# New order of the input-projection blocks, and three kinds of them in whole fp32, in a hybrid decoder layer

## The diff under test

The blocks come in another order: before kv, gk, gq, gv, aq, gk, gq, gv, cc, cx, cb, gz, gz; after gk, gv, kv, gk, gq, aq, gv, gq, cc, cx, cb, gz, gz. gq, cc and cx are no longer split: their own 64 tokens are multiplied as in aq, and the 32 tokens before them (the halo) by a second fp32 product per row block, four row blocks to four quarters of a bank, summed when the block is transposed. The slots over late_landing and w_hi open at chunk 56. Loads of two chunks begin at chunk 24 in place of 16. ScalarE and VectorE now do the side work of a chunk ahead of its split from chunk 8 to the end of the splits (before only in chunks 8 to 31). The two GDN groups start at chunks 49 and 80 in place of 38 and 74, and span 30 and 44 chunks in place of 30 and 50; their SiLUs are placed one by one.

```diff
-FIRST_PAIR, LAST_PAIRS = 16, 6
+FIRST_PAIR, LAST_PAIRS = 24, 6
...
-    return [("kv", at_k),
-            ("gk", gd_k), ("gq", gd_q), ("gv", gd_v),
-            ("aq", at_q),
-            ("gk", gd_k + NB), ("gq", gd_q + NB), ("gv", gd_v + NB),
+    return [("gk", gd_k), ("gv", gd_v), ("kv", at_k),
+            ("gk", gd_k + NB), ("gq", gd_q), ("aq", at_q),
+            ("gv", gd_v + NB), ("gq", gd_q + NB),
             ("cc", conv_w), ("cx", 2 * conv_w), ("cb", 0),
             ("gz", gd_z), ("gz", gd_z + NB)]
...
-    TAIL_END = 10 * (D // P // KPC)
+    TAIL_END = 7 * (D // P // KPC)
...
+    HALOED = ("gq", "cc", "cx")
+    HALO, QTR = 32, P // 4
...
-    EARLY = 4 * CPB
-    SPLIT = [c for c in range(AT_CB * CPB) if c // CPB != AT_AQ]
-    SPLIT_AT = {c: c - AHEAD for c in SPLIT}
-    SPLIT_AT.update({A_Q + n: CPB * AT_AQ + 2 + 2 * n for n in range(AHEAD)})
-    C_SPARE = CPB * AT_Z
+    SPLIT = [c for c in range(AT_CC * CPB) if BLOCKS[c // CPB][0] in WHOLE]
+    SPLIT_AT = {c: c - AHEAD - (c // CPB == AT_V1) for c in SPLIT}
+    C_SPARE = CPB * (AT_Z + 1)
...
-    GDN_SPAN = [30, 50]
-    GDN_START = [4 * CPB + 6, 8 * CPB + 10]
-    SILU_AT = [4 * CPB + 2, 8 * CPB + 5]
-    SQ_AT = SILU_AT[1] + 1
+    GDN_SPAN = [30, 44]
+    GDN_START = [6 * CPB + 1, 10 * CPB]
+    SILU_AT = {44: SILU, 45: 0, 46: 1, 47: 2, 48: 3, 49: LN_EXP, 68: SILU, 69: 4, 70: 5, 71: LN_EXP}
+    Q_SQ_AT = [49, 71]
+    SQ_AT = 72
...
-        h_own = sb("h_own", [P, KT, OWN])
+        h_late = sb("h_late", [P, KT, HALO + OWN])
+        h_own = h_late[:, :, HALO:]
...
+                if c >= TAIL_END and RING <= SLOTS[c] < RING + LATE:
+                    sp.wait_ge(h_own_ready, 1)
...
-                if c < CPB or c >= EARLY:
+                if c < CPB:
                     for o in splits_at(c):
                         hi_of(o)
...
                 side_work(c)
-                if CPB <= c < EARLY:
+                if c >= CPB:
                     for o in splits_at(c):
                         hi_of(o)
...
+            def halo_quarter(c, j, k, bank):
+                rows = slice(k % 4 * QTR, (k % 4 + 1) * QTR)
+                return pe.matmul(tiles(bank, CT)[rows], h_late[:, k, 0:HALO], raw(c)[:, j * CT:(j + 1) * CT],
+                                 start=k < 4, stop=k >= KT - 4)
...
-                    if kind in FOLDED:
-                        ins = own_half(c, h_own[:, k], j, main[:, b % 2, 1], i == 0, i == CPB - 1)
-                    else:
-                        for m in range(MT) if kind in WHOLE else (1,):
-                            ins = three(c, m, b, k, j)
-                ins.then_inc(chunk_done, 1)
+                    ins = own_half(c, h_own[:, KPC * i + j], j, main[:, b % 2, 1], i == 0, i == CPB - 1)
+                if kind in FOLDED:
+                    ins.then_inc(chunk_done, 1)
+                elif i % 2:
+                    for o in (c - 1, c):
+                        for j in range(KPC):
+                            ins = halo_quarter(o, j, KPC * (o % CPB) + j, main[:, b % 2, 0])
+                        ins.then_inc(chunk_done, 1)
...
                     for t in range(CT):
-                        ins = pe.transpose(ps[:, t * P:(t + 1) * P], tok[:, 1, t * P:(t + 1) * P], ident[:])
+                        pe.matmul(ps[:, (t + 1) * P - OWN:(t + 1) * P], tok[:, 1, t * P:(t + 1) * P], fold[:],
+                                  start=True, stop=True)
+                        ins = pe.matmul(ps[:, t * P + HALO:t * P + OWN], tok[:, 0, t * P:(t + 1) * P], fold4[:],
+                                        start=True, stop=True)
```

More of the change, by code:

```diff
@@ L105, in build @@
     NBLK = len(BLOCKS)
-    AT_KV, AT_AQ, AT_CC, AT_CX, AT_CB, AT_Z = 0, 4, 8, 9, 10, 11
-    CONV_BLOCKS = [1, 2, 3, 5, 6, 7]
+    AT_KV, AT_AQ, AT_CC, AT_CX, AT_CB, AT_Z = 2, 5, 8, 9, 10, 11
+    CONV_BLOCKS = [0, 1, 3, 4, 6, 7]
+    CONV_GROUP = [0, 0, 1, 0, 1, 1]
+    AT_V1 = 6
     WHOLE = ("kv", "gk", "gv")
     FOLDED = ("aq", "cb", "gz")
+    HALOED = ("gq", "cc", "cx")
+    HALO, QTR = 32, P // 4
     OW = CT * OWN
@@ L126, in down_at @@
         return up_at(f + 1) + CPB if f < FB - 1 else CHUNKS - NHB * CPG
-    KV_LATE = 3
-    A_KV = CPB + 1 + KV_LATE
+    FIRST_LATE = 3
+    A_KV = CPB * (AT_KV + 1) + 1
     A_Q = CPB * (AT_AQ + 1)
     LEVELS = 7
-    EARLY = 4 * CPB
-    SPLIT = [c for c in range(AT_CB * CPB) if c // CPB != AT_AQ]
-    SPLIT_AT = {c: c - AHEAD for c in SPLIT}
-    SPLIT_AT.update({A_Q + n: CPB * AT_AQ + 2 + 2 * n for n in range(AHEAD)})
-    C_SPARE = CPB * AT_Z
+    SPLIT = [c for c in range(AT_CC * CPB) if BLOCKS[c // CPB][0] in WHOLE]
+    SPLIT_AT = {c: c - AHEAD - (c // CPB == AT_V1) for c in SPLIT}
+    C_SPARE = CPB * (AT_Z + 1)
     SLOTS, PRIOR = slots_of(CHUNKS, TAIL_END, C_SPARE)
     GDN_STEPS = 30
-    GDN_SPAN = [30, 50]
-    GDN_START = [4 * CPB + 6, 8 * CPB + 10]
-    SILU_AT = [4 * CPB + 2, 8 * CPB + 5]
-    SQ_AT = SILU_AT[1] + 1
+    GDN_SPAN = [30, 44]
[3 more added lines that the diff above has]
+    SQ_AT = 72
     A_ROWS = A_KV + 8
-    ROWS_AT = [A_ROWS + 4, GDN_START[1] - 12]
-    DECAY_AT = [ROWS_AT[0] + 3, ROWS_AT[1] + 3]
-    DECAYED_AT = [DECAY_AT[0] + 3, GDN_START[1] + 3]
+    ROWS_AT = [A_ROWS + 4, GDN_START[0] + 24]
+    DECAY_AT = [GDN_START[0] + 1, GDN_START[0] + 27]
+    DECAYED_AT = [GDN_START[0] + 4, GDN_START[1] + 3]
     A_HEADS = GDN_START[0] + 9
@@ L219, in build @@
         buf += [x_sb[:, i // 2, (i % 2) * 2 * NB:(i % 2 + 1) * 2 * NB] for i in range(4)]
-        half = [sb(f"half{i}", [P, NB]) for i in range(6)]
+        half = [sb(f"half{i}", [P, NB if i != 2 else OW]) for i in range(6)]
         x_own = x_sb[:, 0, 0:KT * OWN].rearrange("p (k t) -> p k t", k=KT)
@@ L225, in build @@
         x1 = gdn_k[1][:].rearrange("p c s -> p (c s)").rearrange("p (k t) -> p k t", k=KT)
-        h2 = h_own
+        h2 = h_late[:].rearrange("p k t -> p (k t)")[:, 0:KT * OWN].rearrange("p (k t) -> p k t", k=KT)
         hid = mix[:, 0:2 * CT].rearrange("p (b c) t -> p b c t", b=2)
@@ L232, in build @@
         fold = sb("fold", [P, OWN])
-        own_twice = sb("own_twice", [P, P])
+        fold4 = sb("fold4", [P, HALO])
+        own_twice = half[3][:, 0:P]
+        halo_fourfold = half[3][:, P:2 * P]
         ones = sb("ones", [P, P])
@@ L252, in build @@
         rstd_own = sb("rstd_own", [P, 1])
+        rstd_halo = sb("rstd_halo", [P, 1])
         rstd2 = sb("rstd2", [P, 1])
@@ L349, in turn_block_at @@
         def turn_block_at(b):
+            if b == 0:
+                return after(b) + 1 + FIRST_LATE
             if b == AT_KV:
-                return after(b) + 3 + KV_LATE
+                return after(b) + 3
             return after(b) + (1 if b < AT_CC else 0)
@@ L380, in tap @@
             first = {"gq": 0, "gk": HG, "gv": 2 * HG}[BLOCKS[b][0]]
-            return k * GC_TILES + first + CT * (CONV_BLOCKS.index(b) // 3) + t
+            return k * GC_TILES + first + CT * CONV_GROUP[CONV_BLOCKS.index(b)] + t
         def conv_dst(b):
-            i = CONV_BLOCKS.index(b) // 3
+            i = CONV_GROUP[CONV_BLOCKS.index(b)]
             return {"gk": gdn_k[i], "gq": gdn_q[i], "gv": gdn_v}[BLOCKS[b][0]]
@@ L414, in raw @@
             t = slots(c, 1)[:, 0]
-            if c < CPB:
+            if c // CPB == AT_KV:
                 return t[:, :, 0:KVW + BA]
@@ L423, in width @@
         def width(c):
-            return KVW + BA if c < CPB else NB
+            return KVW + BA if c // CPB == AT_KV else NB
         block = ctx.enter_context(nc.Block())
@@ L449, in _ @@
                     sp.wait_ge(att_o, 2)
-                if c < CPB:
-                    sp.dma_start(raw(c), w_kv[c].rearrange("p (j n) -> p j n", j=KPC)).then_inc(
+                if c >= TAIL_END and RING <= SLOTS[c] < RING + LATE:
+                    sp.wait_ge(h_own_ready, 1)
+                if c // CPB == AT_KV:
+                    sp.dma_start(raw(c), w_kv[c - AT_KV * CPB].rearrange("p (j n) -> p j n", j=KPC)).then_inc(
                         raw_loaded[u % FLYING], 16)
@@ L454, in _ @@
                     n, size = len(LOADS[u]), P * KPC * NB
-                    source = weights[(c - CPB) * size:(c - CPB + n) * size]
+                    first = c - CPB * (c // CPB > AT_KV)
+                    source = weights[first * size:(first + n) * size]
                     sp.dma_start(slots(c, n).rearrange("p u j n -> p (u j n)"), source.rearrange("(p x) -> p x", p=P)).then_inc(
@@ L543, in _ @@
                     pool.wait_ge(h_lo_ready, CPB)
-                    pool.tensor_tensor(h_own[:], h_hi[:, :, S - OWN:S].bitcast(F32), h_lo[:, :, S - OWN:S].bitcast(F32),
+                    pool.tensor_tensor(h_late[:], h_hi[:, :, S - OWN - HALO:S].bitcast(F32),
+                                       h_lo[:, :, S - OWN - HALO:S].bitcast(F32),
                                        ALU.add).then_inc(h_own_ready, 1)
@@ L548, in _ @@
                         decay(i)
```

(100 more changed lines are left out.)

## What the kernel has to compute

```python
h    = rms_norm(x, norm1_g)                      # x: (1, 256, 2048) fp32
proj = h @ w_in                                  # D_IN columns, split into:
(cb, cc, cx, aq, ak, av, gq, gk, gv, gz, gb, ga) = jnp.split(proj, split_points, axis=-1)
yc = rms_norm(cb * causal_conv3(cc * cx))        # 512 columns, 4 groups
ya = rms_norm(sliding_window_attention(aq, ak, av))   # 8 heads of 64, window 128
qkv = silu(causal_conv4(concat(gq, gk, gv)))     # 3 x 1024 columns
o  = gated_delta_rule(*split(qkv), gb, ga)       # 8 heads of 128
yg = rms_norm(o) * silu(gz)
x  = x + concat(yc, ya, yg) @ w_out              # 2048 x 2048
x  = x + relu(rms_norm(x) @ w_up)**2 @ w_down    # 2048 x 8192 x 2048
```

## Where the time went without the edit

| | |
|---|---|
| time, median of 3 (lowest to highest) | 614.24 us (612.14 to 616.18) |
| span of the profiled execution, slowest core | 610.4 us |
| spans of the 8 cores | 602.4 to 610.4 us |
| TensorE matmul busy | 503.7 us (83%) |
| VectorE, ScalarE, GpSimd busy | 207.9, 170.3, 67.3 us |
| moved by DMA | 175.64 MB, mean 288 GB/s |
| chain of waits that ended last: DMA, TensorE, VectorE, ScalarE | 62%, 21%, 8%, 4% |

### Profiler output for the unedited kernel

One profiled execution on the slowest core, in us unless ns is written; L12 is line 12 of the kernel. 1 busy time (PEld: TensorE's weight loads), 2 busy tenths in 40 slices (PEclk: granted clock), 3 DMA queues, 4 the chain that ended last, 5 costly groups with the idle time before them and its releaser, 6 DMA issues.

```text
span 610.4 us, 6339 instructions; the slowest of 8 cores (602.4 to 610.4 us)
## 1 busy us (share of the span) xinstructions
PE 503.7 (83%) x2478; PEld 280.6 (46%) x2478; DVE 207.9 (34%) x322; ACT 170.3 (28%) x278; POOL 67.3 (11%) x90
## 2 busy tenths in 40 slices
PE   4999799898899979999999987666676767667677
PEld 4787584787688856555444322221222212222123
DVE  4886954577976695543203000000000000000000
ACT  5946335824443774133012100000000000000001
POOL 1398231002100300210000000000000000000000
PEclk9989799899999989999999998999999999999999
DMA  8999697644433667999999999999999999999995
GB/s 247 331 330 325 214 245 262 207 137 139 140 137 116 230 238 258 319 334 337 348 345 335 311 343 347 345 341 336 324 345 337 346 344 330 338 345 345 340 346 172
DMA packets 28174, 175.64 MB, mean 288 GB/s; under 512 B 3024, under 2 KB 5616, under 8 KB 8560
## 3 DMA queue, kind: packets, MB, share of 16 engines
q1 hardware_dynamic: 27088, 172.37, 83.5%
q10 hardware_dynamic: 1056, 2.86, 2.1%
HBM read 174.94 MB, written 0.28 MB: 287 GB/s over the span
## 4 chain that ended last, share of the span: by engine, by line
DMA 62%; PE 21%; DVE 8%; ACT 4%; issue 2%; POOL 1%; SPq 0%; ACTq 0%; DVEq 0%; POOLq 0%
DMA landing<-in_weights 28%; DMA late_landing<-in_weights 13%; DMA hi_landing<-in_weights 11%; DMA spare_landing<-in_weights 7%; PE main L1161 5%; PE main L1163 5%; PE main L1162 5%; DVE ring L844 3%; DMA buf<-in_x_t 2%; DVE gdn_k L996 2%; ACT w_hi L568 1%; DMA landing<-in_w_kv 1%; POOL x_sb L496 1%; DVE gdn_v L996 1%; PE side L1380 1%
## 5 line engine op out<-in xcount | busy, mean ns | idle before, releaser
L1161 PE MATMUL main<-w_hi,h_hi 128*128 128x512 f32 (+1 forms) x224 | 92.9, 415 | 19.8 <-DVE ring L842 9.8
L844 DVE TENSOR_TENSOR ring<-landing,w_hi 128x1024 fp32r<-128x1024 f32 x64 | 87.9, 1385 | 37.1 <-ACT w_hi L568 36.8
L886 DVE TENSOR_TENSOR mix<-q_sq 128x256 f32<-128x256 f32 x16 | 6.8, 425 | 260.6 <-ACT q_sq L767 260.6
L1163 PE MATMUL main<-w_hi,h_lo 128*128 128x512 f32 (+1 forms) x224 | 87.8, 392 | 0.0
L1162 PE MATMUL main<-ring,h_hi 128*128 128x512 f32 (+1 forms) x224 | 87.5, 391 | 0.0
L568 ACT ACTIVATE w_hi<-landing 128x1024 fp32r<-128x1024 f32 x64 | 65.7, 1053 | 12.4 <-DVE half L940 7.7
L1168 PE MATMUL side<-landing,h_own 128*64 128x512 f32 x200 | 47.9, 602 | 23.8 <-DMA landing<-in_weights 23.8
L774 ACT ACTIVATE tok<-side,rstd 128x512 f32<-128x512 f32 x16 | 11.0, 687 | 197.4 <-PE side L1168 197.4
L1168 PE MATMUL main<-landing,mix 128*64 128x512 f32 x232 | 55.5, 601 | 11.2 <-DMA landing<-in_weights 11.0
L1161 PEld LDWEIGHTS main<-w_hi,h_hi 128*128 128x128 f32 x224 | 44.5, 199 | 32.8 <-DVE ring L844 12.2
L1168 PE MATMUL side<-late_landing,h_own 128*64 128x512 f32 x144 | 36.1, 629 | 15.8 <-DMA late_landing<-in_weights 15.8
(11 more groups left out here) (245 smaller groups left out, 524.2 us busy)
## 6 DMA issues: line engine op xcount, KB each, us to landing
landing<-in_weights SPq DMA_DIRECT2D x95, 1024.0 KB, 15.1
late_landing<-in_weights SPq DMA_DIRECT2D x28, 1024.0 KB, 15.4
hi_landing<-in_weights SPq DMA_DIRECT2D x18, 1024.0 KB, 15.7
spare_landing<-in_weights SPq DMA_DIRECT2D x12, 1024.0 KB, 15.6
landing<-in_weights SPq DMA_DIRECT2D x8, 512.0 KB, 7.3
hi_landing<-in_weights SPq DMA_DIRECT2D x6, 512.0 KB, 10.2
landing<-in_w_kv SPq DMA_DIRECT2D x8, 272.0 KB, 9.1
buf<-in_x_t SPq DMA_DIRECT2D x4, 512.0 KB, 8.6
```

Source lines behind the costliest of these rows:

```text
L844: dve.tensor_tensor(low(c), raw(c), high(c).bitcast(F32), ALU.subtract).then_inc(lo_ready, 1)
L886: dve.tensor_tensor(hid[:, f % 2], relu, relu, ALU.mult).then_inc(hid_ready, 1)
L1161: pe.matmul(o, hi, w_h, start=k == 0, stop=False)
L1163: return pe.matmul(o, lo, w_h, start=False, stop=k == KT - 1)
```

## On the chip

Change in run time: -4.3%.

| | before | changed |
|---|---|---|
| time, median | 614.92 us | 586.18 us (584.11 to 591.28) |
| ratio, 95% interval | | 0.957 (0.951 to 0.963) |
| a second chip: time, ratio | 618.2 us | 584.95 us, 0.947 (0.943 to 0.951) |
| span of the profiled execution, slowest core | 610.4 us | 582.4 us |
| TensorE, VectorE, ScalarE busy | 503.7, 207.9, 170.3 us | 514.6, 168.3, 142.4 us |

What follows compares the result with a forecast made beforehand. Bound first by TensorE freeing ring slots, then by the weight stream at 337 GB/s. Chunk 56 near 155 us, 391 us of streaming, 6 us tail, 6 us unhidden GDN chain and 4 us from span to time gave 562 us, range 549 to 582.

Steps and rivals of the forecast that it cites:

- an unsplit block saves TensorE nothing: In gq, cc and cx blocks, whole fp32 with the halo adding 0.45 to 0.9 us a chunk gains TensorE nothing.
- the stream waits for slots: From 120 to 160 us of the kernel before, the 18-chunk ring is full; the stream falls to 108 to 156 GB/s.
- 56 chunks are done near 155 us: In the changed kernel, TensorE was to end chunk 56 near 155 us, when w_hi, h_hi and h_lo come free.
- 119 us of products from 9 us on and 30% more: Up to chunk 56: 119 us of TensorE products from about 9 us; waits, side products and clock dips had added about 30%.
- The ring of 32 must hide the GDN chain over chunks 56 to 80: Over chunks 56 to 80 the enlarged ring hides the GDN chain, with 6 us allowed for what it doesn't.
- The sum: After chunk 56: 254 chunks x 1.54 = 391 us, plus a 6 us tail, give 552 us.
- the 337 GB/s named beside it: From about 240 us to the end the weight stream runs at this limit, 1.54 us per 0.52 MB chunk.
- chunk 80 of the kernel before at 250 us: Kernel before: fitted 250 us for chunk 80, then 230 chunks x 1.54 = 354 us and 6 us tail, 610.
- the forecast span of 558: Whole changed kernel: 552 us plus 6 us the ring doesn't hide; 4 us between span and time make 562.
- The rival: Halo at 0.9 us a chunk (+14 us TensorE), side work starving all-token blocks: near 625 us; slower by over 1%, 0.04.

## Review

### Why the forecast had the direction and the mechanism, and missed the size

The forecast was 562 us, 549 to 582; the changed kernel took 586.2 us against 614.9 before (585.0 against 618.2 on a second chip). The ring is the set of buffers in SBUF that the weights stream into in chunks of 0.52 MB; the halo is the 32 tokens ahead of a core's own 64; a GDN group is the chain of 30 steps of the gated delta rule for four heads, placed beside the chunks.

**The main cause of the gain.** 14 slots of the ring (7.3 MB) open when TensorE has done 56 chunks in place of 80, in a stretch where TensorE needs about 3 us a chunk and a chunk streams in 1.54. With only that put back to 80 chunks the kernel took 598.6 us, where a version with the slots at 56 took 580.6 on the same chip: 18.0 us. (That version differs from the changed kernel only in doing the splits of eight chunks ahead of the side work, which is worth nothing: 585.0 against 585.3 us on one chip.) The other 13.2 us (611.8 to 598.6) come from what is left of the change: a kernel with the new order of blocks, the new places of side work, loads of two chunks from chunk 24 and the last four slots at chunk 96 in place of 88, but gq, cc and cx still split, took 599.1 us. Unsplitting these blocks is worth nothing by itself; it is what lets the slots open early.

**What held.** That an unsplit block saves TensorE nothing: 1.43 us a chunk against 1.36. That the stream waits for slots: in the three kernels whose late slots open at chunk 80, whatever their order, 371.6, 372.1 and 371.6 us pass from the turn of cx (the transposing of the cx block, right after chunk 80) to the end. That 56 chunks are done near 155 us, in the profiled core:

```profile
154.52 1.00 PE L1438 MATMUL side<-gdn_q,gdn_k 128*128 128x64 f32 x8
155.45 1.08 PE L1184 MATMUL main<-landing,h_late 128*64 128x512 f32 x4
```

That agreement is luck in part. The forecast's own terms, 119 us of products from 9 us on and 30% more, give 164 us and not 155; and six of the eight cores of this profile, and all eight on the second chip, began chunk 56 at 148 to 151 us. The profiled core had the lower clock that is told of below.

**The step that failed.** "The ring of 32 must hide the GDN chain over chunks 56 to 80; I allow 6 us for what it doesn't." It hid less there, and it had to hide both GDN groups, chunks 56 to 121. From 155.4 to 228.4 us TensorE did 24 chunks in 73.0 us; the stream could have brought these and the 14 of the new slots in 38 x 1.54 = 59 us, so it had stood still for 14 us by chunk 80. At 306.5 us, after chunk 121, TensorE had taken 151.1 us for 66 chunks, which stream in 66 x 1.54 = 102 us; the 14 slots and the last 4 lend 28 us. The difference, 151 - 102 - 28 = about 22 us, is a stall of the stream where 6 had been allowed (23 us on the second chip). From 228 to 306 us the queue that issues the loads waited for TensorE in 71 of 78 us, and for nothing else; in the kernel before it waited in that stage only for loads to land. Of the 151 us the weights' own products are about 24 x 1.43 + 42 x 0.93 = 73 us; the other 78 are side products, mostly of the two GDN groups, turns of blocks, and waits. The groups of TensorE from 155 to 306 us show the three costliest of them beside the gaps that ended on ScalarE or VectorE:

```profile
L1470 PE MATMUL side<-buf,half 128*128 128x128 f32 x96 | 13.7, 286 | 3.0 <-ACT buf L802 1.7 <-DVE half L1120 1.3
L1461 PE MATMUL side<-buf 128*128 128x128 f32 x96 | 13.2, 281 | 0.0
...
L1404 PE MATMUL side<-ident,buf 128*128 128x128 f32 x56 | 9.0, 284 | 0.0
```

TensorE's busy time leaves under 5 us of the 151 idle:

```profile
155.00:228.00 73.00, 70.19 (x465) 36.68 (x464) 33.26 (x77) 22.33 (x50) 12.34 (x8) 1.00 0.89 280
228.00:306.00 78.00, 75.95 (x441) 40.91 (x434) 29.93 (x50) 21.02 (x33) 8.16 (x6) 1.00 0.92 310
```

So it is work and not latency. Leaving out 12 of the 16 halo products of each gq, cc and cx block, all of them ahead of chunk 80, showed it: TensorE was 8.1 us earlier at chunk 80 and after chunk 121, and the end of the span came 8.0 us earlier (7.2 us by the medians). Had the ring hidden this stage, the end would not have moved. No run took work off TensorE behind chunk 80 alone, so the share of the second group rests on the sum and on the queue's waits.

**A second term.** The sum took 1.54 us a chunk to the end. A chunk holds 0.524 MB, which at the 337 GB/s named beside it is 1.56 us; 1.54 is 340 GB/s, the rate of the best stretches. The last stage ran slower than either. In the changed kernel 328 - 122 - 36 = 170 chunks had still to be loaded after 306.5 us, and TensorE's last product on a chunk waits for its load until 576.7 us:

```profile
576.71 1.08 PE L1184 MATMUL main<-late_landing,mix 128*64 128x512 f32 x4 [0.22 <-DMA late_landing<-in_weights]
```

That is 1.59 us a chunk, and 5.7 us of tail follow. In the kernel before it is 1.60, from 237.8 us (80 chunks done, 98 in or under way) to 604.8:

```profile
604.76 1.08 PE L1168 MATMUL main<-hi_landing,mix 128*64 128x512 f32 x4 [0.18 <-DMA hi_landing<-in_weights]
```

The forecast had placed chunk 80 of the kernel before at 250 us to make its end fit; the trace has it at 237.8 us, and 372.6 us from there to the end. The fit hid 12 us, most of it the rate, in the wrong term. So of the 24.4 us between the forecast span of 558 and the measured 582.4, about 16 are the ring's stall (22 against 6) and 8 the rate behind it. If a chunk is counted at 1.59 us in the stage before as well, the stall is 17 us, and the shares are 11 and 13.

**The rival** (halo products at 0.9 us a chunk, starved all-token blocks, 625 us) did not come: a halo product cost about half an own one (1.00 against 1.86 us for two chunks), and TensorE was idle for 12.3 us in all in front of split products, 11.6 of them before its first product.

**Left open.** Why the new order reaches the turn of cx 13.3 us earlier (225.5 against 238.8 us) with gq, cc and cx still split was not taken apart: fewer clock dips (a mean granted clock of 1.00 against 0.95 up to 155 us in these two profiles), side products moved out of the all-token blocks, and fewer waits for VectorE are all in the traces, and none was tried by itself.

### What to carry to other kernels

Where a stream waits for slots, compare at each point of the list the time that the consumer has taken since the slots opened with what the stream needs for as many chunks: the largest lag beyond the ring's depth is added to the end, and it can lie well behind the stage that looked like the bottleneck. Here opening buffers earlier was worth 18 us, while 32 splits fewer on ScalarE and VectorE were worth nothing. A rewrite of a block that saves its engine nothing may still pay if it frees them. Take a landmark's time from the timeline before building a sum on it; do not solve for it from the end. Take the rate of a stream over the whole stage that the sum covers, not from its best stretches.

### What the runs showed of the hardware

Four fp32 products, each with 32 stationary columns and its own quarter of the bank's rows, cost about half of four with 64 columns and a half each: 1.00 against 1.86 us for two chunks. The Trainium skill, TensorEngine Tiling (Array Packing), Theoretical Speedup, gives up to 4 times where the small dimension is at most 32 and up to 2 times at 64; by that rule the halo would cost half, and the trace agrees nearly, with a ratio of 1.86. The same pair of unsplit and split products gives 0.47 us for a 64-column fp32 product (1.86 / 4) against 0.23 for an fp32r one of 128 columns; if two 64-column ones run side by side, each takes an estimated 0.93 us, four times as long. The Trainium skill, FP8 and Floating Point Precision, TensorE Precision Notes, says that true fp32 takes four passes through the array, and the trace agrees with that estimate (0.93 against 0.23 us).

The granted clock differed between profiles of nearly the same list. In the changed kernel's first profile core 6, the slowest, had a mean of 0.94 from 0 to 155 us and began chunk 56 at 155.4 us; it stood at about 0.81 in three stretches, from 20 to 40, 84 to 100 and about 125 to 142 us, and at 1.00 in the rest. The version that differs only in the splits of eight chunks (ahead of the side work) had 1.00 there on its slowest core, started its products 1.8 us sooner (9.8 against 11.6 us) and began chunk 56 at 148.7 us. The spans were 582.4 and 578.9 us.

```profile
0.00:155.00 155.00, 142.67 (x691) 109.06 (x692) 91.23 (x137) 75.33 (x122) 42.13 (x76) 0.94 0.80 253
```

```profile
0.00:155.00 155.00, 142.80 (x734) 106.81 (x734) 93.17 (x141) 77.64 (x127) 45.08 (x77) 1.00 0.82 268
```

The first fence is the changed kernel, the second that version (the view by stretch again). TensorE was busy for 143 of the 155 us in both, so the busy time of this stretch alone does not tell why the clocks differed; that stays open. The part of the 6.7 us between the two at chunk 56 that the clock made was not measured by itself.
